# The last expert's output is finished behind the overflow branch instead of ahead of it

**Profiler page.** One profiled execution on the slowest core, in us unless ns is written; L12 is line 12 of the kernel. 1 busy time (PEld: TensorE's weight loads), 2 busy tenths in 40 slices (PEclk: granted clock), 3 DMA queues, 4 the chain that ended last, 5 costly groups with the idle time before them and its releaser, 6 DMA issues.

```text
span 1641.3 us, 22020 instructions
## 1 busy us (share of the span) xinstructions
PE 1570.4 (96%) x7716; PEld 1325.2 (81%) x7716; DVE 1286.3 (78%) x1500; ACT 1086.3 (66%) x1408; POOL 55.3 (3%) x91
## 2 busy tenths in 40 slices
PE   7999999998989996999999999999999999999996
PEld 7898888887988884788888888888888887887884
DVE  5955445455797755799899999999999999999996
ACT  5555444445566644678778778778778777778773
POOL 1100000000000000003000000000000000000100
PEclk9999999999999997999999999999999999999998
DMA  9535454553420436697999999999999999999992
GB/s 376 189 146 190 172 190 179 215 194 141 166 93 26 180 116 244 243 380 272 371 380 376 372 378 377 372 376 371 376 378 368 375 381 361 374 395 358 411 394 81
DMA packets 66732, 465.04 MB, mean 283 GB/s; under 512 B 7392, under 2 KB 7536, under 8 KB 12528
## 3 DMA queue, kind: packets, MB, share of 16 engines
q1 hardware_dynamic: 62160, 447.98, 71.2%
q0 software_dynamic: 4240, 15.21, 2.5%
q10 hardware_dynamic: 272, 1.05, 0.2%
HBM read 458.44 MB, written 5.78 MB: 283 GB/s over the span
## 4 chain that ended last, share of the span: by engine, by line
PE 56%; issue 35%; DVE 6%; POOL 1%; ACT 1%; DMA 0%; POOLq 0%; DVEq 0%; ACTq 0%
PE ps L314 53%; DVE buf_b L1062 3%; PE ps L1438 1%; DVE w_lo L298 1%; PE ps L1271 1%; POOL stat L405 0%; PE ps L1546 0%; POOL row L375 0%; DVE buf_c L971 0%; POOL stat L402 0%; ACT w_hi L291 0%; DMA buf_c<-x_rows,slot_row 0%; DVE buf_b L933 0%; PE ps L1504 0%; PE ps L1538 0%
## 5 line engine op out<-in xcount | busy, mean ns | idle before, releaser
L298 DVE TENSOR_TENSOR w_lo<-raw,w_hi 128x1024 fp32r<-128x1024 f32 x838 | 982.4, 1220 | 202.0 <-ACT w_hi L291 201.3
L291 ACT ACTIVATE w_hi<-raw 128x1024 fp32r<-128x1024 f32 x838 | 842.4, 1056 | 323.2 <-PE ps L314 315.3
L314 PE MATMUL ps<-w_hi,xt_hi 128*128 128x512 f32 x1552 | 614.1, 396 | 2.1 <-DVE xt_lo L1160 1.6
L314 PE MATMUL ps<-w_lo,xt_hi 128*128 128x512 f32 x1552 | 606.5, 391 | 0.0
L314 PE MATMUL ps<-w_hi,xt_lo 128*128 128x512 f32 x1552 | 605.1, 390 | 0.0
L314 PEld LDWEIGHTS ps<-w_hi,xt_hi 128*128 128x128 f32 x1552 | 292.0, 188 | 63.4 <-issue 5.2
L314 PEld LDWEIGHTS ps<-w_lo,xt_hi 128*128 128x128 f32 x1552 | 291.8, 188 | 62.4
L314 PEld LDWEIGHTS ps<-w_hi,xt_lo 128*128 128x128 f32 x1552 | 292.3, 188 | 58.6
L314 PE MATMUL ps<-w_hi,hn_hi 128*128 128x512 f32 (+1 forms) x304 | 117.4, 386 | 3.1 <-DVE hn_lo L839 1.7
L314 PE MATMUL ps<-w_lo,hn_hi 128*128 128x512 f32 (+1 forms) x304 | 116.6, 384 | 0.0
L314 PE MATMUL ps<-w_hi,hn_lo 128*128 128x512 f32 (+1 forms) x304 | 116.6, 383 | 0.0
(11 more groups left out here) (221 smaller groups left out, 1016.5 us busy)
## 6 DMA issues: line engine op xcount, KB each, us to landing
raw<-stream SPq DMA_DIRECT2D x419, 1024.0 KB, 7.0
row<-rows POOLq DMA_DIRECT2D x10, 512.0 KB, 4.8
y_rows<-buf_b POOLq DMA_DIRECT2D x7, 512.0 KB, 9.1
buf_b<-mem SPq DMA_DIRECT2D x2, 1024.0 KB, 6.1
res<-x SPq DMA_DIRECT2D x1, 1024.0 KB, 17.7
buf_a<-stream SPq DMA_DIRECT2D x1, 1024.0 KB, 6.9
buf_v<-stream SPq DMA_DIRECT2D x1, 1024.0 KB, 8.9
buf_b<-stream SPq DMA_DIRECT2D x1, 1024.0 KB, 4.8
```

Source lines behind the costliest of these rows:

```text
L291: nc.scalar.activation(w_hi[:, r % SPLIT, o], source(u, early)[:, o], ACT.Copy).then_inc(s_hi, 1)
L298: ins = nc.vector.tensor_tensor(w_lo[:, r % SPLIT, o], source(u, early)[:, o], w_hi[:, r % SPLIT, o].bitcast(F32), ALU.subtract)
L314: mm = nc.tensor.matmul(out_ap, lhs, rhs, start=start and i == 0, stop=stop and i == 2)
```

**Old kernel.**

| what | us |
| --- | --- |
| time, median of 3 runs (lowest to highest) | 1644.67 (1643.29 to 1646.05) |
| the profiled execution's own time | 1643.12 |
| its span in the profile | 1641.3 |
| busy in the span: TensorE / VectorE / ScalarE / GpSimd | 1570.4 / 1286.3 / 1086.3 / 55.3 |
| end of the last weight product of the last expert | 1622.23 |
| start of the store of the result | 1636.98 |

**Reference program.**

```python
def rms_norm(x, g):
    xf = x.astype(jnp.float32)
    y = xf * lax.rsqrt(jnp.mean(xf * xf, axis=-1, keepdims=True) + EPS)
    return (y * g.astype(jnp.float32)).astype(x.dtype)

def moe_swiglu(h, w_router, w_gu, w_down):
    ...
    out = jnp.zeros_like(h)
    for e in range(N_EXPERTS):
        out = out + swiglu(h, w_gu[e], w_down[e]) * gates[..., e:e + 1].astype(h.dtype)
    return out

# the end of reference():
        x = x + rms_norm(y, ffn_post_g[i])
    return x
```

**Patch.** On ScalarE and VectorE, the end of `experts(0)` (`y_high`; `y_low`, both `combined`, the wait for the last addition) moves behind the `If`, with semaphore targets worked out from the flag's register instead of constants. Inside the `If` it stands once more, ahead of the second pass. TensorE keeps its `combine` ahead of its branch. The memset with `s_fin0` goes; ScalarE's square of block `b` waits for `s_acc` to reach 6 (block 0) or 8 (block 1), the counts of that block's own additions.

```diff
@@ scalar
                 expert(E - 1, False, True)
-                y_high(p)
 
             experts(0)
             act.wait_ge(s_over, 1)
             flag = act.value_load(over_i[0:1, 0:1], min_val=0, max_val=1)
             with act.If(flag > 0):
+                y_high(0)
                 experts(1)
-            act.wait_ge(s_fin0, 1)
-            statistics("post_ffn1", acc, tok_b)
+            y_high(flag)
+            for b in range(NB):
+                act.wait_ge(s_acc, flag * 8 + (6 + 2 * b))
+                nc.scalar.activation(tok_b[:, b, :], acc[:, b, :], ACT.Square,
+                                     accum_out=stat[:, 0, STAT["post_ffn1"], b:b + 1]).then_inc(s_sq, 1)
@@ vector
                 expert(E - 1, False, True)
+
+            def finish(p):
+
                 y_low(p)
                 combined(p, 0)
                 combined(p, 1, 0)
-                dve.wait_ge(s_acc, 8 * (p + 1))
+                dve.wait_ge(s_acc, p * 8 + 8)
 
             experts(0)
             flag = dve.value_load(over_i[0:1, 0:1], min_val=0, max_val=1)
             with dve.If(flag > 0):
+                finish(0)
                 experts(1)
-            nc.vector.memset(over[:, :], 0.0).then_inc(s_fin0, 1)
+            finish(flag)
             add_to_residual("post_ffn1", acc, 9, tok_c, s_fin)
```

More of the change, by code:

```diff
@@ L199, in build @@
         s_tab, s_lt = sem("s_tab"), sem("s_lt")
-        s_fin0, s_fin, s_out = sem("s_fin0"), sem("s_fin"), sem("s_out")
+        s_fin, s_out = sem("s_fin"), sem("s_out")
         block = ctx.enter_context(nc.Block())
```

**Effect.** New time over old: 0.9974, so close to no change.

The changed kernel takes 1639.28 us (median of 11 runs, 1638.02 to 1641.96) against 1644.82 us before (11 runs, 1642.40 to 1646.05). The ratio is 0.9974 with a 95% interval of 0.9966 to 0.9981: 4.3 us faster, between 3.1 and 5.6. The two medians are 5.54 us apart, more than the ratio gives, because the runs of either kernel fall into a lower and an upper group 2 to 3 us apart (before 1642.4 to 1643.3 and 1644.7 to 1646.1, after 1638.0 to 1639.3 and 1641.1 to 1642.0) and the two medians fall into different groups; between the medians of the lower groups it is 4.35 us, of the upper ones 3.5 us. The profiled executions have spans of 1641.3 and 1637.4 us, 3.9 us apart.

The account below looks back on a forecast made before the run. One chain, not any engine's throughput, was taken as the bound. 1644.67 less 4.65 us (nearly all the 3.81 us jump, the rest the early square) gave 1640.0; stated 1640.2 us, range 1638.6 to 1642.4.

Parts of the forecast that it names:

- The cause of the gain: VectorE, after its last addition into acc: the 3.81 us jump, moved ahead of the finish, falls into 4.89 us of idle time.
- all 3.81 us the jump: VectorE, between last addition and memset: the 3.81 us gap, put down to issue, counted whole as jump.
- the other term of the sum: ScalarE, behind the additions: block 0's square starts early, at 1626.70, without waiting for block 1; 0.84 us of the forecast.
- a jump fits into its 5.72 us of idle time: ScalarE, before its high parts: a jump as long as VectorE's 3.81 us fits into 5.72 us of idle time.
- The register targets: Semaphore targets taken from registers: worked out while an engine waits or executes, costing at most some tenths of a us.
- The rival to the slower side: Code behind the jump: another 3.81 us stall on each of two engines returns 7.6 us, giving 1647.6 us; slower had 0.03.

**Why the prediction was right in size, and where it was wrong.**

**The cause of the gain.** VectorE loaded the overflow flag and jumped over the whole second pass between its last addition and the gain products, with nothing else to do; the gap was 3.81 us and all of the rest of the kernel waited for it. The change puts that jump where VectorE waits 4.89 us anyway for ScalarE's high parts. That wait is still 4.89 us and the gap is 0.04 us. With only VectorE's finish moved behind its branch, and ScalarE's copy left ahead of its own, the kernel had a ratio of 0.9973 to before, the full change 0.9974. This step held: the forecast was 1640.2 us, measured 1639.28 us, and by the ratio 4.3 us (3.1 to 5.6) were gained where 4.65 were summed. The traces give 3.93 us, and 3.77 of them are the gap. That the time came so close says little of the other term of the sum, 0.84 us: it is smaller than the interval, and only the rows show that it was wrong.

**What the gap was.** The prediction called all 3.81 us the jump. Taking VectorE's jump and its second pass out of the kernel before, with the load of the flag kept, left 1.00 us; a jump over one memset in their place left 1.20 us. The jump over the second pass is thus 2.8 us and the load of the flag about 1.0. For the sum it made no difference, since both move together.

**The early squares: the step that failed.** The sum gave 0.84 us to the square of block 0 that starts before block 1 is added. GpSimd's inverse root was to run beside VectorE's two gain products and be done by their end, so that the residual came 2.60 us behind the last addition (1628.40 to 1631.0). It took 3.34 us. The squares did end early, 1.19 us behind the last addition, and GpSimd was called at 1629.76. But its first instruction took 1.17 us instead of 0.19 and ended 0.05 us after VectorE's second gain product. The inverse root did not run beside these products, as the forecast had it; it came behind them, and VectorE waited 0.94 us for it, as long as before the change (0.96 us). With the squares made to wait for all additions, the residual came only 0.07 us later; with one gain product left out, GpSimd's instruction took 0.19 us again and the residual came 0.98 us earlier. So the term of 0.84 us was worth under 0.1 us, and nearly all of the gain is VectorE's jump.

**ScalarE.** The prediction said that a jump fits into its 5.72 us of idle time ahead of the high parts, and it does. But it was not needed: with ScalarE's copy ahead of its branch, the first square still was released by VectorE, 3.22 us after the copy. The squares' own change alone, with both jumps where they were, gave a ratio of 0.9991 (0.9982 to 1.0000) and 0.74 us in the trace: there GpSimd's part ran while VectorE was in its jump.

**The register targets.** The prediction allowed the semaphore targets worked out from the flag's register at most some tenths. There is no sign of a cost: from the first to the last of the four additions it is 3.31 us, before the change 3.24, and the gain products come 0.04 us behind them.

**The rival to the slower side**, further stalls of 3.81 us between links behind the jump, did not occur; no gap of VectorE behind the low parts is above 0.94 us, and that one is the wait for GpSimd.

**What to carry to other kernels.**

A branch that is never taken into its body still costs its jump, and a gap put down to issue behind a flag load is the place to look: move the branch to where its engine waits for another, as long as that wait is longer than the gap (here 4.89 us against 3.81). Moving it on the one engine that is on the path was enough here. Before counting an earlier start as a gain, look at what its consumer does beside the work that is then running: here the next link on GpSimd did not run beside two products of VectorE, so a start a microsecond earlier was worth 0.07 us. A small row of GpSimd that ends just behind a row of VectorE is the sign to look for. What would now shorten the chain is having the inverse root ahead of the second product; that was not tried as a kernel with the whole computation.

**What the hardware showed that I had not expected.**

GpSimd is held by some instructions of VectorE. The instruction for the mean (2 numbers per partition) occurs 13 times in the kernel before; two of them take 1.16 us, the others 0.19. Both long ones were called near the start of the second of two gain products of VectorE. VectorE and GpSimd at one of them, in the kernel before:

```profile
66.22 2.36 DVE L852 TENSOR_TENSOR buf_c<-buf_b,row 128x1024 f32<-128x1024 f32 x2
```

```profile
67.47 1.16 POOL L402 TENSOR_SCALAR stat<-stat 128x2 f32<-128x2 f32 x1 [19.60 <-ACT buf_a L535]
```

VectorE ends at 68.58 and GpSimd at 68.63, 0.05 us later; at the other, VectorE ends at 555.34 and GpSimd at 555.38. In the changed kernel it is 1630.88 and 1630.93. So the trace of before already held the fact that the forecast lacked. The Trainium skill, page "GPSIMD Engine Reference", section "Specifications", lists GpSimd's interfaces to SBUF as shared with VectorE, with contention when VectorE's instruction has two SBUF inputs. The gain products have two, and the trace agrees.

The same trace shows instructions of VectorE that do not hold it. Another instruction of GpSimd occurs twice in the expert block, first beside VectorE's low parts of the weights, which read two tiles in SBUF, then beside the low parts of the tokens, which read one tile in SBUF and one in PSUM:

```profile
746.82 2.36 DVE L298 TENSOR_TENSOR w_lo<-raw,w_hi 128x1024 fp32r<-128x1024 f32 x2 [0.34 <-ACT w_hi L291]
754.90 0.69 DVE L982 TENSOR_TENSOR xt_lo<-ps,xt_hi 128x512 fp32r<-128x512 f32 x1
```

```profile
746.91 1.23 POOL L477 TENSOR_SCALAR y_row<-ln_row 128x4 int32<-128x4 f32 x1
755.01 0.23 POOL L477 TENSOR_SCALAR y_row<-ln_row 128x4 int32<-128x4 f32 x1
```

The first took 1.23 us, to 0.10 us behind the end of the first of the two instructions beside it (748.04). The second took 0.23 us and ended at 755.24, 0.35 us before VectorE's instruction did. So it is not any work of VectorE that holds GpSimd; whether a gain product that reads `acc` from PSUM would leave it free was not tried.

The two engines' jumps over a second pass need not be alike: VectorE's gap was 3.81 and 4.04 us in two kernels, while ScalarE, with only VectorE's finish moved, had loaded its flag, jumped and was waiting for VectorE again within 3.22 us.
